# The expert stage of a transformer layer on one core: 2 MB weight loads in 16 KB runs, a float32r bias, and the scatter moved into the next expert

**Profile.** One profiled execution on the slowest core, in us unless ns is written; L12 is line 12 of the kernel. 1 busy time (PEld: TensorE's weight loads), 2 busy tenths in 40 slices (PEclk: granted clock), 3 DMA queues, 4 the chain that ended last, 5 costly groups with the idle time before them and its releaser, 6 DMA issues.

```text
span 1291.8 us, 14894 instructions
## 1 busy us (share of the span) xinstructions
PE 1198.3 (93%) x5752; PEld 553.4 (43%) x5752; DVE 330.2 (26%) x662; ACT 266.0 (21%) x392; POOL 205.5 (16%) x66
## 2 busy tenths in 40 slices
PE   7999999998999999999999999999999999999996
PEld 6788898975333333333333333333333333233332
DVE  3742344144111221111122211111221111122212
ACT  5554445432111111111111111111111111111112
POOL 8776777730000000000000000000000000000000
PEclk9999999997999999999999999999999999999999
DMA  9554446668899999999999999999999999999960
GB/s 315 181 163 154 172 163 213 248 257 325 325 419 414 402 417 410 417 416 416 416 417 417 416 412 418 414 416 417 416 413 416 414 416 417 417 418 414 415 267 32
DMA packets 97657, 453.01 MB, mean 351 GB/s; under 512 B 9326, under 2 KB 9884, under 8 KB 64828
## 3 DMA queue, kind: packets, MB, share of 16 engines
q1 hardware_dynamic: 97568, 452.59, 88.1%
q10 hardware_dynamic: 60, 0.02, 0.0%
HBM read 451.53 MB, written 1.05 MB: 350 GB/s over the span
## 4 chain that ended last, share of the span: by engine, by line
PE 88%; ACT 6%; DVE 3%; issue 2%; POOL 0%; DMA 0%; DVEq 0%; SPq 0%; ACTq 0%
PE ps L1496 34%; PE ps L1532 18%; PE ps L1185 10%; PE ps L1449 5%; PE ps L1550 5%; PE ps L1506 5%; PE ps L1229 4%; PE ps L1457 2%; ACT shared L707 2%; ACT shared L711 2%; PE ps L1345 1%; ACT shared L734 1%; ACT shared L731 1%; PE ps L1512 1%; PE ps L1163 1%
## 5 line engine op out<-in xcount | busy, mean ns | idle before, releaser
L1496 PE MATMUL ps<-late,shared 128*64 128x512 f32 x1256 | 277.5, 594 | 0.0
L454 POOL TENSOR_TENSOR pairs<-raw,pairs 128x2048 fp32r<-128x2048 f32 x42 | 196.3, 4684 | 75.2 <-ACT pairs L536 75.1
L1137 DVE TENSOR_TENSOR rows<-ps,rows 128x512 f32<-128x512 f32 x128 | 79.5, 684 | 351.3 <-PE ps L1550 351.3
L1496 PEld LDWEIGHTS ps<-late,shared 128*64 128x64 f32 x1256 | 88.2, 137 | 183.5 <-issue 183.5
L1532 PE MATMUL ps<-late,shared 128*64 128x512 f32 x640 | 144.0, 596 | 17.7 <-ACT shared L731 17.7
L1185 PE MATMUL ps<-pairs,hT 128*128 128x512 f32 x576 | 134.4, 394 | 2.5 <-POOL pairs L454 2.5
L1125 DVE TENSOR_SCALAR shared<-ps 128x512 f32<-128x512 f32 x32 | 22.1, 692 | 422.2 <-PE ps L1506 422.2
L723 ACT ACTIVATE shared<-ps 128x256 f32<-128x256 f32 x32 | 12.3, 383 | 571.4 <-PE ps L1512 571.4
L1185 PEld LDWEIGHTS ps<-pairs,hT 128*128 128x128 f32 x576 | 108.7, 190 | 26.2 <-POOL pairs L454 3.0
L1496 PE MATMUL ps<-raw,shared 128*64 128x512 f32 x512 | 117.1, 594 | 0.0
L536 ACT ACTIVATE pairs<-raw 128x2048 fp32r<-128x2048 f32 x42 | 80.2, 1915 | 66.6 <-PE ps L1185 37.4
(11 more groups left out here) (197 smaller groups left out, 886.0 us busy)
## 6 DMA issues: line engine op xcount, KB each, us to landing
late<-in_w_e SPq DMA_DIRECT2D x237, 1024.0 KB, 8.9
raw<-in_w_e SPq DMA_DIRECT2D x96, 1024.0 KB, 8.7
shared<-in_w_e SPq DMA_DIRECT2D x50, 1024.0 KB, 7.7
raw<-in_w_in SPq DMA_DIRECT2D x18, 1024.0 KB, 5.1
raw<-in_w_xk SPq DMA_DIRECT2D x4, 1024.0 KB, 5.0
raw<-in_w_mix_out SPq DMA_DIRECT2D x4, 1024.0 KB, 5.0
raw<-in_w_xv SPq DMA_DIRECT2D x4, 1024.0 KB, 5.6
raw<-in_w_xq SPq DMA_DIRECT2D x4, 1024.0 KB, 5.0
```

The source lines that it names most:

```text
L454: g.tensor_tensor(low, raw_half(m), high, ALU.subtract).then_inc(s["low_made"], 1)
L1137: V.tensor_tensor(rows[:, t, c], ps[:, SCATTER_BANKS[k], :], rows[:, t, c], ALU.add).then_inc(s[f"y_added{k}"], 1)
L1496: last = M.matmul(ps[64 * j:64 * j + 64, HIDDEN_BANKS[h], :], xeT[:, c % 4, (c // 4) * SLOTS:(c // 4 + 1) * SLOTS], chunk(k * CHUNKS + c, ...
```

**Old kernel.**

- median of 3 runs: 1293.7 us (1293.34 to 1296.84)
- span of the profiled execution: 1291.8 us, first to last instruction
- PE busy: 1198.3 us, 93% of the span
- DVE, ACT, POOL busy: 26%, 21%, 16%
- bytes by DMA: 453.01 MB, mean 351 GB/s
- mean granted TensorE clock: 0.992

**Computes.**

```python
def _moe(h, w_router, b_router, w1, b1, w2, b2):
    ...
    logits = (xf @ w_router + b_router).astype(jnp.float32)
    top_v, top_i = lax.top_k(logits, TOP_K)
    gates = jax.nn.softmax(top_v, axis=-1)
    ...
    def expert_block(args):
        xblk, e = args
        hcat = xblk @ w1[e] + b1[e]
        glu = jnp.minimum(hcat[:, :D_FF_EXPERT], SWIGLU_LIMIT)
        lin = jnp.clip(hcat[:, D_FF_EXPERT:], -SWIGLU_LIMIT, SWIGLU_LIMIT)
        act = (lin + 1.0) * glu * jax.nn.sigmoid(SWIGLU_ALPHA * glu)
        return act @ w2[e] + b2[e]
    ...
    y = jnp.einsum('tkd,tk->td', y_assign.reshape(T, TOP_K, D), gates.astype(yb.dtype))
```

**Modification.** Five edits, all for the expert stage.

- Chunks are 2 MiB: four for w1, 256 rows each, and two for w2, 512 rows each. A partition gets consecutive rows, two of w1 or four of w2, as one run of 16 KB. There are eight slots. Which rows a partition holds is therefore interleaved, so `gathered` and act are written in an order that puts the rows of one `part` side by side (`by_part`, `act_by_part`).
- The bias: `b1_parts` holds high and low float32r parts of the biases in 4 x 32 partitions, `pick_e` is 128 x 128, and one float32r matmul for each bank covers all its 128 partitions. It starts the expert, ahead of the first layer. The biases are loaded and split in the first part of the layer.
- The scatter of an expert stands behind the first chunk of the next expert's first layer; that of the last one behind the loop. DVE's additions move with it, and the first four experts are written out for DVE too.
- `gather_T` stands behind the transposes of act on PE, and ACT's copies change places to match.
- Two chunks of the first expert go to other places (`from_glu`; `sgu_vectors` with `side_rows`), and the first round of loads is written out one by one.

```diff
-W1_CHUNKS, W2_CHUNKS = DC, DC // 2
+HALF_CHUNK = 2 * D
+CHUNK = 2 * HALF_CHUNK
+W1_SUB, W2_SUB = 2, 4
+W1_CHUNKS, W2_CHUNKS = DC // W1_SUB, DC // W2_SUB
-N_CHUNK_SLOTS = 16
+N_CHUNK_SLOTS = 8
-EXTRA_CHUNKS = (0, 6, 7)
+EXTRA_CHUNKS = (W1_CHUNKS - 1, W1_CHUNKS)
...
+            def chunk_source(c, e):
+
+                k = c % CHUNKS
+                if k < W1_CHUNKS:
+                    rows_ = a["w_e1"][0, e, k * W1_SUB * P:(k + 1) * W1_SUB * P, :]
+                    return rows_.rearrange("(p i) n -> p (i n)", i=W1_SUB)
+                k -= W1_CHUNKS
+                rows_ = a["w_e2"][0, e, k * W2_SUB * P:(k + 1) * W2_SUB * P, :]
+                return rows_.rearrange("(p i) n -> p (i n)", i=W2_SUB)
...
+                if n == 2 * PIECES.index("xk0"):
+
+                    filled(sp, "o1")
+                    for q in range(4):
...
+            filled(sp, "vm11")
+            load_chunk(0, 0, True)
+            filled(sp, "ao3")
+            load_chunk(1, 0, True)
+            sp.wait_ge(s["b1_split"], 1)
+            sp.dma_start(from_glu, chunk_source(EXTRA_CHUNKS[0], 0)).then_inc(extra_full[0], 16)
+            sp.wait_ge(s["low_made"], HALVES - 2)
+            load_chunk(2, 0, True)
+            sp.wait_ge(s["low_made"], HALVES)
+            load_chunk(5, 0, True)
+            filled(sp, "x210")
+            load_chunk(6, 1, True)
+            filled(sp, "x211")
+            load_chunk(7, 1, True)
+            load_chunk(8, 1, True)
+            load_chunk(9, 1, True)
+            sp.wait_ge(s["x2_normed"], 4)
+            last_extra = chunk_source(EXTRA_CHUNKS[1], 0)
+            sp.dma_start(sgu_vectors[:], last_extra[:, 0:HALF_CHUNK]).then_inc(extra_full[1], 16)
+            filled(sp, "lg1")
+            sp.dma_start(side_rows, last_extra[:, HALF_CHUNK:CHUNK]).then_inc(extra_full[1], 16)
...
+                by_part = gathered.rearrange("s (b i p) -> s b p i", b=W1_CHUNKS // 2, i=W1_SUB)
+                in_rows = ps[:, GATHER_BANK, :].rearrange("s (b p i) -> s b p i", b=W1_CHUNKS // 2, i=W1_SUB)
+                A.activation(by_part, in_rows, ACT.Copy).then_inc(s["gather_copied"], 1)
...
+            ve.wait_ge(s["b1_in"], 64)
+            V.tensor_copy(b1_parts[:], b1_rows).then_inc(s["b1_high"], 1)
+            ve.wait_ge(s["b1_high"], 1)
+            for q in (1, 3):
+                e = slice(N_EXP * q, N_EXP * (q + 1))
+                last = V.tensor_tensor(b1_parts[e, :], b1_rows[e, :], b1_parts[e, :], ALU.subtract)
+            last.then_inc(s["b1_split"], 1)
...
+                V.tensor_scalar(pick_e[:], same_half[:], pick[:, bass.ds(v, 1)], None, ALU.mult).then_inc(
+                    s["pick_e_made"], 1)
...
+                if not is_first:
+                    add_scattered(v)
+
+                ve.wait_ge(s["chunk_used"], v * (CHUNKS - 1) + W1_CHUNKS)
...
-                V.tensor_tensor(act, lin, sig, ALU.mult).then_inc(s["act_made"], 1)
...
+                V.tensor_tensor(act_by_part, in_rows(lin), in_rows(sig), ALU.mult).then_inc(s["act_made"], 1)
...
+                pe.wait_ge(s["pick_e_made"], v + 1)
+                for h in range(2):
+                    M.matmul(ps[:, HIDDEN_BANKS[h], :], pick_e[:], b1_parts[:, h * HALF:(h + 1) * HALF],
+                             start=True, stop=False, skip_group_check=True)
                 pe.wait_ge(s["xeT_made"], v + 1)
                 for c in range(W1_CHUNKS):
                     chunk_arrived(i, k * CHUNKS + c, step_is_first)
...
+                    if c == 0 and not step_is_first:
+                        scatter(v)
...
-                gather_T(v + 2)
...
                 last.then_inc(s["actT_filled"], 1)
+                gather_T(v + 2)
```

More of the change, by code:

```diff
@@ L336, in load_half @@
                     raw_full[n % N_RAW_SLOTS], 16)
-            def load_chunk(c, e, step_is_first=False):
[L340 to L351, removed]
+            def chunk_source(c, e):
[6 more added lines that the diff above has]
+                return rows_.rearrange("(p i) n -> p (i n)", i=W2_SUB)
+            def load_chunk(c, e, step_is_first=False):
+                slot = slot_of(c, step_is_first)
+                sp.dma_start(chunk_slots[slot], chunk_source(c, e)).then_inc(chunk_full[slot], 16)
             def chunk_was_used(v, c):
@@ new lines, in _ @@
+            load_chunk(7, 1, True)
[6 more added lines that the diff above has]
+            sp.dma_start(side_rows, last_extra[:, HALF_CHUNK:CHUNK]).then_inc(extra_full[1], 16)
+            in_turn = [c for c in range(UNROLL * CHUNKS) if c not in EXTRA_CHUNKS]
@@ L425, in _ @@
+            for turn in range(N_CHUNK_SLOTS, len(in_turn)):
+                before = in_turn[turn - N_CHUNK_SLOTS]
+                chunk_was_used(before // CHUNKS, before % CHUNKS)
+                load_chunk(in_turn[turn], in_turn[turn] // CHUNKS, True)
             sp.wait_ge(s["trips_made"], 1)
@@ L720, in expert @@
             def expert(v):
+                sc.wait_ge(s["glu_made"], v + 1)
+                A.activation(sig, glu, ACT.Sigmoid, scale=ALPHA).then_inc(s["sig_made"], 1)
                 sc.wait_ge(s["putT_filled"], v + 1)
@@ L1543, in expert @@
-                pe.wait_ge(s["y_copied"], v + 1)
-                if step_is_first and k == 3:
-                    output_biases(k)
-                for t in range(TT):
-                    for j in range(2):
-                        q = slice(64 * j, 64 * j + 64)
-                        begun = step_is_first and 2 * t + j == k
-                        M.matmul(ps[:, SCATTER_BANKS[2 * t + j], :], putT[q, t, :], y_rows[q, :], start=not begun,
-                                 stop=True, skip_group_check=True).then_inc(s["scatter_filled"], 1)
+                            last = M.matmul(ps[64 * j:64 * j + 64, Y_BANK, :], actT[:, part, c * SLOTS:(c + 1) * SLOTS],
+                                            w[:, j * HALF:(j + 1) * HALF], start=c + part == 0,
+                                            stop=c == W2_CHUNKS - 1 and part == W2_SUB - 1, skip_group_check=True)
@@ L1554, in _ @@
+                    last.then_inc(s["chunk_used"] if c < W2_CHUNKS - 1 else s["y_filled"], 1)
+            pe.wait_ge(s["b1_split"], 1)
             for k in range(UNROLL):
```

199 lines of the change are left out of this document (99 added, 100 removed).

**Forecast.** PE and the loads were taken as two bounds side by side, the loads becoming the later. Bytes flowing from 340.6 us, plus 882.8 for 358 MiB, 3.55 and 10.8, gave a 1237.8 us span; with 1.9 more, 1240 us, range 1228 to 1262.

**Outcome.** The kernel now needs 4.0% less time.

The changed kernel takes **1242.65 us** (median of 4 runs, 1238.46 to 1244.9) against 1293.54 (1293.34 to 1296.84) for the kernel before: a ratio of 0.9603, 95% interval 0.9587 to 0.9619, 51 us less. The profiled execution has a span of 1240.9 us and a time of 1242.61; the sum of the prediction had 1237.8 and 1240.

What follows compares the result with a forecast made beforehand.

Steps and rivals of the forecast that it cites:

- PE per expert: PE's time for one expert in the expert stage, claimed to fall from 30.28 to 27.8 us.
- The scatter's step: Scatter behind the next expert's bias and first chunk: PE's wait for ACT's Y bank copy goes, saving 0.69 us per expert.
- The bias: Per expert on PE: eight float32 passes of 1.86 us become two float32r passes of 0.45 in all, saving 1.41.
- The middle: On PE between an expert's first and second layer: 4.4 us instead of 4.76, saving 0.36 (0.2 to 0.7).
- The gathered copy: ACT's copy of the gathered rows, now written in strides: up to twice its 0.60 us stays hidden.
- Loads: Expert weight loads in runs of 16 KB: 2.466 us per MiB, 425 GB/s, 29.6 us per expert.
- The lead: PE's cover against slower loads: shrinks 1.8 us per expert, gone about half way, then chunk waits of some 25 us.
- The hole in the queue: Load queue at the first expert: empty from 333.6 us, next slot free at 338.3, bytes flowing again from 340.6.
- The run length brings nothing: Rival on the loads: 16 KB runs gain nothing, 2.497 us per MiB, 1251 us, or 1259 at 416 GB/s; chance 0.20.
- PE stays the bound: Rival: PE sets the end, needing 0.77 us more per expert than summed; 1257 us at a 29.1 period; chance 0.07.
- Worse packets: Rival: 16 KB packets are served worse, slower than before from 2.617 us per MiB, 1320 us at 390 GB/s; chance 0.08.
- Faster loads: Rival: loads beat the extrapolation, 1229 us at 2.436 us per MiB, about 1220 at the ports' ceiling; chance 0.08.

Runs made afterwards that it cites:

- the repeat: The changed kernel run again without any change, on the chip of three kernels that fill slots differently: 1240.27 us (1238.63 to 1241.19), ratio 0.9601.

**Why the prediction came out.**

**The mechanism held.** There are two bounds side by side, PE's pace with its lead and the load queue, and the end is the later of them. The loads alone: short runs give 1253 and 1259 us with the same or a cheaper PE. PE alone: 1229 us with half the loads, 1253 with the scatter back, 1280 with the bias dear as well. The changed kernel lies at 1243, with waits for chunks at its end, and its experts take 9 us more than with half the loads. Neither half of the change would have brought the 51 us: with the old price of PE it is 1280 or more, with short runs 1253 to 1259.

**PE per expert: 28.25, not 27.8.** The scatter's step was right (no wait ahead of it, 28.86 - 28.25 = 0.61 saved of the 0.69 that I had; most of the rest goes to the first layer, 3.58 + 10.47 = 14.05 us in two pieces where one piece takes 13.88 to 13.91). The bias was mis-sized: 0.66 instead of 0.45, because I took the price of a pass in a long row of passes for two that stand between work of another shape; it saves 1.20, not 1.41. The middle is 4.53 instead of 4.4: act at 1.06 against the 1.0 that I took, the rest in the steps between. The gathered copy grew on ACT from 0.60 to 1.08 us and is hidden, as reckoned (no wait for it in the list but one of 0.6, for the first expert).

**Loads: 2.45 us per MiB, not 2.466.** The 2 MiB chunks land 4.89 to 4.91 us apart when the queue is fed, 428 GB/s where I had 425. A packet of 16 KB takes 611 to 613 ns where 8 KB take 309 to 312 and 4 KB 159 to 162: 8 KB more cost 302 ns, so some 9 ns per packet stand by themselves, where I had 7.6. The way to it, from two run lengths to a third, held.

**The lead lasted longer.** With 28.25 and 29.37 it shrinks by 1.1 us per expert, not 1.8, and was gone at about 980 us instead of half way, so that waits for chunks are 7 us and not 25. Both errors go the same way, and neither moves the end much, because the end doesn't come from the lead but from the queue.

**The start and the end.** The first layer starts at 314.96 (310.81 in the repeat) instead of 312.9. The hole in the queue that was worked out, the next slot free at 338.3, is in the trace: the load behind it is issued at 340.59 (336.45 in the repeat), 2.3 us later than that, and by its landing its bytes flow 2.8 us later than I had. One step of the sum failed: I let the queue stay fed from there. By the landings of the trace five more loads come late, up to 407 us, 5 us in all (391 GB/s in 345 to 375 us), because PE frees the slots of the first experts more slowly than I had it: from bias to bias the second takes 30.16 us, 5.03 for each chunk where a load takes 4.89, and the third and fourth 29.3, since they also hold passes for the output biases (L1511, 1.91 us in the second and 1.05 in the third), which my sum left out. The last chunk lands at 1224.45, predicted 1223.4. Another step was missing: I let PE wait for the last chunk alone, with half a second layer to go (1224.45 + 3.55 = 1228.0); in fact PE waited for the last expert's fourth chunk before, and still had its whole middle and second layer to do, to 1230.05. That is 2 us more. Against these 2.8, 5 and 2 us stands the rate: at 4.893 us per 2 MiB, 358 MiB take 875.9 us and not 882.8, 7 less. So the sum came within 3 us of the span by errors that nearly cancel; that it is so near is luck, the two bounds and which of them is the later are not.

**The rivals.** "The run length brings nothing" is refuted by the two kernels with short runs, which give 1253 and 1259; it had 1251 and 1259. "PE stays the bound" is refuted by half the loads (9 us less from the second expert to the end, with PE's work the same) and by the strides left out (1 us less there for 11.5 us of PE). It was nearer than I thought: it needed 0.77 us per expert over my sum, and 0.45 of it came about. "Worse packets" is refuted: 16 KB move in 611 ns beside full queues, so the row of the instruction queue said nothing on these. "Faster loads" is half of the way: 2.45 lies between 2.466 and 2.436. The Trainium skill (DMA: Bandwidth & Descriptors, section Where 436 GB/s comes from) puts the ports' ceiling at 435 GB/s; the trace stays 1.6% under it at 428, with all engines busy.

**What stays open.** Why two bias passes between the scatter or the second layer and the first layer cost 0.20 us more than passes in a row was only seen, not taken apart. And whether ten places that are all used again, instead of eight and two used once, would close the hole at 310 to 370 us was not tried.

**What to carry to other kernels.**

Where an engine and its loads run at nearly the same pace, work out both ends apart, the engine's as start plus items times period, the queue's as the last moment at which it runs short plus the bytes left over the rate; the later one is the time, and a saving on the other shows little or not at all. Look for that last moment behind the first hole too: later items can free their places more slowly than the steady pace has it. A lead of a few buffers can hide a slower supplier for a whole run, so "nobody waits for it" does not say that it is faster. Starting loads earlier helps only where the places to put them are not the limit; here they were full anyway, and the queue waited for the same release.

**What was not expected of the hardware.**

- At the same run length 1 MiB and 2 MiB transfers move at the same rate (2.487 and 2.4855 us per MiB in a queue that is kept full), and runs of 4, 8 and 16 KB give 2.56, 2.486 and 2.45.
- A write of 128x512 in steps costs DVE 1.06 us instead of 0.69 to 0.70, and ACT 1.08 instead of 0.60.
- Float32r passes of 128x512 cost 0.23 us each behind one another, and 0.66 for two that stand alone between 128x64 tiles: by that price 0.20 us once.
